# Layer 1's windowed attention: two heads at a time, the band mask added by a matrix product

### What does this kernel compute?

```python
def window_gqa(h_lat, h_ctx, w_qkv, w_o, q_gain, k_gain, sink, cos, sin, ctx_out):
    ...
    s_w = jnp.einsum('bnqhgd,bnkhd->bnhgqk', qb, k_w).astype(jnp.float32) * scale
    s_c = jnp.einsum('bnqhgd,bkhd->bnhgqk', qb, k_c).astype(jnp.float32) * scale
    ...
    valid = (jnp.abs(rel) <= WINDOW)[None] & ((kpos >= 0) & (kpos < L))[:, None, :]
    s_w = jnp.where(valid[None, :, None, None], s_w, NEG_INF)
    sink_b = jnp.broadcast_to(sink_f[None, None, :, :, None, None], s_w.shape[:-1] + (1,))
    n_ctx = k_c.shape[1]
    p = jax.nn.softmax(jnp.concatenate([s_w, s_c, sink_b], axis=-1), axis=-1)
    ...
    o = jnp.einsum('bnhgqk,bnkhd->bnqhgd', p_w, v_w) + jnp.einsum('bnhgqk,bkhd->bnqhgd', p_c, v_c)
    out_l = o.reshape(B, L, B_WIDTH) @ w_o
```

### What does the change do?

A new stage `pairs` takes the place of `soft` in this layer; `soft` stays for the second block. An item is now two heads (one chunk of 128 partitions) and one block of 128 queries: 16 items. Both heads' scores go to the two banks of one PSUM buffer, the mask is added there by a product of an identity matrix with the band table, and no `logits` are written: the maximum and the exponential read PSUM, and the scale is applied in the exponential. The small statistics are done for two heads at once. The value products alternate between the heads for each block of keys. Two rounded tables and the negated sink are made at the start of the stage. The three functions called `pairs` below are those of PE, ACT and DVE, in this order.

```diff
+            def pairs(s):
+                b = s.b
+                waits_of(pe, s)
+                n = B_Q_HEADS // 2 * 2
+                for c in range(2):
+                    pe.matmul(bank[c], con("swap"), gk[:, c, :], start=True, stop=True).then_inc(S["s_swap"], 1)
+                pe.wait_ge(S["s_swapped"], b["s_swapped"] + 2)
+                pe.wait_ge(S["s_tables"], b["s_tables"] + 3)
+                sides = (slice(0, HD), slice(HD, P))
+
+                def scores(i):
+                    hp, q = divmod(i, 2)
+                    kv = 2 * hp // B_GROUP
+                    if i >= 2:
+                        pe.wait_ge(S["s_probs"], b["s_probs"] + 2 * (i - 1))
+                    for side, lanes in enumerate(sides):
+                        pe.matmul(ps[i % 2][:, side, :], gq[lanes, hp, q * P:(q + 1) * P],
+                                  gk[lanes, kv // 2 + (0 if kv % 2 == side else 2), :], start=True, stop=False)
+                    for side in range(2):
+                        last = pe.matmul(ps[i % 2][:, side, 0:SEQ], ident_r, band_r[:, q * SEQ:(q + 1) * SEQ], start=False, stop=True)
+                    last.then_inc(S["s_scores"], 1)
+
+                def turn(i):
+                    for side in range(2):
+                        pe.wait_ge(S["s_attn"], b["s_attn"] + 2 * i + side + 1)
+                        if i:
+                            pe.wait_ge(S["s_copied"], b["s_copied"] + 2 * i + side - 1)
+                        for k in range(4):
+                            last = pe.transpose(ps[2][:, side, k * P:(k + 1) * P], attn[:, side, k * P:(k + 1) * P], con("ident"))
+                        last.then_inc(S["s_turned"], 1)
+
+                def weigh(i):
+                    hp, q = divmod(i, 2)
+                    kv = 2 * hp // B_GROUP
+                    pe.wait_ge(S["s_copied"], b["s_copied"] + 2 * i + 2)
+                    ...
+                    for k in range(4):
+                        for side, lanes in enumerate(sides):
+                            last = pe.matmul(pm[lanes, hp % 2, q * P:(q + 1) * P], gv[:, k, kv * HD:(kv + 1) * HD],
+                                             pair_t[:, 2 * (i % 2) + side, k * P:(k + 1) * P], start=k == 0, stop=k == 3)
+                    if q:
+                        last.then_inc(S["s_chunk"], 1)
+            ...
+            def pairs(s):
+                ...
+                for i in range(n):
+                    r = 2 * (i % 2)
+                    act.wait_ge(S["s_neg"], b["s_neg"] + i + 1)
+                    if i >= 2:
+                        act.wait_ge(S["s_attn"], b["s_attn"] + 2 * (i - 1))
+                    for side in range(2):
+                        nc.scalar.activation(probs[:, r + side, :], ps[i % 2][:, side, :], ACT.Exp, bias=stats[:, 12 + r + side:13 + r + side],
+                                             scale=HD ** -0.5, accum_out=stats[:, 20 + r + side:21 + r + side]).then_inc(S["s_probs"], 1)
+                    act.wait_ge(S["s_shift"], b["s_shift"] + i + 1)
+                    nc.scalar.activation(stats[:, 16 + r:18 + r], stats[:, 16 + r:18 + r], ACT.Exp).then_inc(S["s_sink"], 1)
+                    if i:
+                        copied(i - 1)
+            ...
+            def pairs(s):
+                b, n = s.b, B_Q_HEADS // 2 * 2
+                less_sink = stats[:, 32:32 + B_Q_HEADS]
+                waits_of(dve, s)
+                nc.vector.tensor_copy(ident_r, con("ident")).then_inc(S["s_tables"], 1)
+                nc.vector.tensor_copy(band_r, con("band")).then_inc(S["s_tables"], 1)
+                nc.vector.tensor_scalar(less_sink, vec("sink"), -1.0, None, ALU.mult).then_inc(S["s_tables"], 1)
+                ...
+                def maximum(i):
+                    r = 2 * (i % 2)
+                    dve.wait_ge(S["s_scores"], b["s_scores"] + i + 1)
+                    nc.vector.tensor_reduce(stats[:, 8 + r:10 + r], ps[i % 2][:, :, :], AX, ALU.max).then_inc(S["s_max"], 1)
+                ...
+                def normed(i):
+                    r = 2 * (i % 2)
+                    dve.wait_ge(S["s_rcp"], b["s_rcp"] + i + 1)
+                    for side in range(2):
+                        if i:
+                            dve.wait_ge(S["s_turned"], b["s_turned"] + 2 * i + side - 1)
+                        nc.vector.tensor_scalar(attn[:, side, :], probs[:, r + side, :], stats[:, 28 + r + side:29 + r + side], None,
+                                                ALU.mult).then_inc(S["s_attn"], 1)
+                ...
+                for i in range(n):
+                    if i + 1 < n:
+                        maximum(i + 1)
+                        negative(i + 1)
+                        shift(i + 1)
+                    total(i)
+                    reciprocal(i)
+                    normed(i)
+                    if i >= 3 and i % 2:
+                        chunk_out((i - 3) // 2)
+                chunk_out(n // 2 - 1)
```

More of the change, by code:

```diff
@@ L210, in __init__ @@
                      after=None, mod=None, layer=None, which=None, wi=None, wo=None, dim=None, dest=None, ch0=0, rot=None, cos=None,
-                     sin=None, tiles=None, items=(), scale=None, v=None, out=None, per=None, swap=False,
+                     sin=None, tiles=None, items=(), scale=None, v=None, out=None, per=None,
                      pair=None, i=None, filler=None, steps=(), conv=None, next=None, early=0, runs=(), beside=None, late=None):
@@ L223, in __init__ @@
             self.tiles, self.items, self.scale, self.v, self.i = tiles, items, scale, v, i
-            self.out, self.per, self.swap, self.filler, self.runs, self.steps, self.conv, self.next, self.early = out, per, swap, filler, runs, steps, conv, next, early
+            self.out, self.per, self.filler, self.runs, self.steps, self.conv, self.next, self.early = out, per, filler, runs, steps, conv, next, early
             self.b = Counter(counts)
@@ L339, in value_units, with soft @@
         return Stage("values", run=add(run), tiles=tiles, dest=dest, h=norms[-1])
-    def soft(items, scale, v, out, per, waits, swap=False, filler=None, beside=None):
+    def soft(items, scale, v, out, per, waits, filler=None, beside=None):
         n = len(items)
-        return Stage("soft", items=items, scale=scale, v=v, out=out, per=per, waits=waits, swap=swap, filler=filler, beside=beside).takes(
+        return Stage("soft", items=items, scale=scale, v=v, out=out, per=per, waits=waits, filler=filler, beside=beside).takes(
             s_scores=n, s_masked=n, s_max=n, s_neg=n, s_probs=n, s_sink=n if items[0]["sink"] is not None else 0,
             s_total=n if items[0]["sink"] is not None else 0, s_rcp=n, s_attn=n, s_turned=n,
-            s_copied=n, s_chunk=n // per, s_hi=n // per, s_out=n // per, s_swap=2 if swap else 0, s_swapped=2 if swap else 0)
+            s_copied=n, s_chunk=n // per, s_hi=n // per, s_out=n // per)
     def plan_layer0():
@@ L379, in plan_layer1 @@
         v = value_units(Run("gv", 1, KC, 2 * P, cols_of(b_w_qkv[0], D + B_KV_HEADS * HD, 2 * P), "act"), 4, "gv")
[L380 to L389, removed]
+        s = Stage("pairs", waits=[("head_done", k.b["head_done"] + 1), ("psum_read_act", v.run.f0 + 1)])
+        n = B_Q_HEADS // 2 * 2
+        s.takes(s_swap=2, s_swapped=2, s_tables=3, s_scores=n, s_max=n, s_neg=n, s_shift=n, s_probs=2 * n, s_sink=n, s_total=n,
+                s_rcp=n, s_attn=2 * n, s_turned=2 * n, s_copied=2 * n, s_chunk=n // 2, s_hi=n // 2, s_out=n // 2)
         run = add(Run("gwo", 4, KC, 2 * P, cols_of(b_w_o[0], 0, 2 * P), "dve"))
@@ L513, in build @@
     rot_gain = place("rot_gain", (2, P))
+    ident_r = place("ident_r", (P,), chunk_at + SEQ * 4, F32R)
+    band_r = place("band_r", (2 * SEQ,), chunk_at + SEQ * 4 + P * 4, F32R)
     arena = at[0]
@@ L556, in build @@
     prob2, logits = tmp("prob2", 16, (BOTH,)), tmp("logits", 4, (2, BOTH))
+    pair_t = tmp("pair_t", 12, (4, BOTH))
     lam_t = tmp("lam_t", 12, (2, HD))
@@ L1008, in soft @@
                 waits_of(pe, s)
[L1009 to L1012, removed]
                 def scores(i):
@@ L1048, in soft @@
                         beside(s, i)
+                    if i + 2 < n:
+                        scores(i + 2)
+                    turn(i)
+                    if i:
+                        weigh(i - 1)
+                weigh(n - 1)
+            def pairs(s):
+                b = s.b
+                waits_of(pe, s)
+                n = B_Q_HEADS // 2 * 2
+                for c in range(2):
[26 more added lines that the diff above has]
+                    pe.wait_ge(S["s_copied"], b["s_copied"] + 2 * i + 2)
+                    if q == 0 and hp >= 2:
+                        pe.wait_ge(S["s_out"], b["s_out"] + hp - 1)
+                    for k in range(4):
[4 more added lines that the diff above has]
+                        last.then_inc(S["s_chunk"], 1)
+                scores(0)
+                scores(1)
+                for i in range(n):
```

(64 more changed lines are left out.)

### What does the profiler show before the change?

How to read it: one execution, slowest core, us unless ns; L and a number is a source line. 1 busy time by engine, 2 the same in 40 slices (tenths; PEclk the granted TensorE clock), 3 DMA queues, 4 the chain that set the end, 5 groups by cost and what they waited for, 6 DMA issues and landing times.

```text
span 3035.8 us, 43779 instructions
## 1 busy us (share of the span) xinstructions
PE 2852.6 (94%) x18162; PEld 2545.6 (84%) x18162; DVE 2008.9 (66%) x2974; ACT 1177.2 (39%) x1580; POOL 524.1 (17%) x400
## 2 busy tenths in 40 slices
PE   4999999979999999999999999888989998989999
PEld 3888887749888888888857999887989997989999
DVE  3767754476767667465676656985566779755665
ACT  4212254474222242222645334444444444453443
POOL 0200100010101111010000112991000049800000
PEclk8999999999999999999989999999999999999999
DMA  7645532203556444453303656453466664425565
GB/s 245 183 153 185 182 103 72 68 1 100 180 174 191 146 146 147 133 167 112 117 1 84 181 168 180 120 154 95 140 174 180 171 170 119 140 90 187 153 175 146
DMA packets 593174, 427.39 MB, mean 141 GB/s; under 512 B 16848, under 2 KB 571088, under 8 KB 592720
## 3 DMA queue, kind: packets, MB, share of 16 engines
q1 hardware_dynamic: 592976, 424.59, 47.2%
HBM read 423.50 MB, written 1.05 MB: 140 GB/s over the span
## 4 chain that ended last, share of the span: by engine, by line
PE 69%; POOL 12%; DVE 8%; ACT 5%; DMA 3%; issue 2%; SPq 0%; ACTq 0%; DVEq 0%; POOLq 0%
PE ps L721 20%; PE ps L723 20%; PE ps L722 20%; POOL cb_product L2407 6%; DVE w_lo L1651 3%; POOL cb_sum L2413 3%; ACT w_hi L1181 3%; PE pm L1039 1%; PE ps L1019 1%; DMA raw<-in_w_in 1%; POOL cc_product L2407 1%; PE ps L1027 1%; DVE tap_t L2356 1%; PE ps L942 1%; PE ps L941 1%
## 5 line engine op out<-in xcount | busy, mean ns | idle before, releaser
L721 PE MATMUL ps<-h_hi,w_hi 128*128 128x256 f32 (+1 forms) x3744 | 1197.6, 320 | 62.4 <-DVE h_lo L1775 24.9
L722 PE MATMUL ps<-h_lo,w_hi 128*128 128x256 f32 (+1 forms) x3744 | 1187.3, 317 | 0.0
L723 PE MATMUL ps<-h_hi,w_lo 128*128 128x256 f32 (+1 forms) x3744 | 1186.7, 317 | 0.0
L1651 DVE TENSOR_TENSOR w_lo<-raw,w_hi 128x2048 fp32r<-128x2048 f32 (+2 forms) x376 | 811.5, 2159 | 351.1 <-ACT w_hi L1181 348.4
L721 PEld LDWEIGHTS ps<-h_hi,w_hi 128*128 128x128 f32 x3744 | 725.0, 194 | 117.5 <-issue 40.1
L1181 ACT CAST w_hi<-raw 128x2048 fp32r<-128x2048 f32 (+2 forms) x376 | 631.1, 1679 | 454.5 <-PE ps L723 296.6
L722 PEld LDWEIGHTS ps<-h_lo,w_hi 128*128 128x128 f32 x3744 | 725.4, 194 | 43.8 <-issue 0.5
L723 PEld LDWEIGHTS ps<-h_hi,w_lo 128*128 128x128 f32 x3744 | 724.7, 194 | 43.3
L2380 POOL TENSOR_TENSOR act_lo<-sil,act_hi 128x512 fp32r<-128x512 f32 (+1 forms) x132 | 159.7, 1210 | 1917.1 <-DVE act_hi L1895 1367.4
L721 PE MATMUL ps<-act_hi,w_hi 128*128 128x256 f32 (+1 forms) x1122 | 367.8, 328 | 1.1 <-DVE w_lo L1651 1.0
L722 PE MATMUL ps<-act_lo,w_hi 128*128 128x256 f32 (+1 forms) x1122 | 366.5, 327 | 0.0
(11 more groups left out here) (276 smaller groups left out, 2994.3 us busy)
## 6 DMA issues: line engine op xcount, KB each, us to landing
chunk_w<-in_ada_t SPq DMA_DIRECT2D x128, 512.0 KB, 3.4
raw<-in_w_in SPq DMA_DIRECT2D x62, 1024.0 KB, 5.4
raw<-in_ffn_pre_wi SPq DMA_DIRECT2D x88, 512.0 KB, 5.3
raw<-in_ffn_post_wi SPq DMA_DIRECT2D x88, 512.0 KB, 5.2
raw<-in_ffn_pre_wo SPq DMA_DIRECT2D x32, 704.0 KB, 4.6
raw<-in_ffn_post_wo SPq DMA_DIRECT2D x32, 704.0 KB, 4.7
raw<-in_w_ffn_gate SPq DMA_DIRECT2D x44, 512.0 KB, 4.0
raw<-in_w_ffn_up SPq DMA_DIRECT2D x44, 512.0 KB, 5.3
```

Source lines behind the costliest of these rows:

```text
L721: pe.matmul(o, hi, x_hi[:, k, tok], start=k == 0, stop=False)
L722: pe.matmul(o, hi, x_lo[:, k, tok], start=False, stop=False)
L723: return pe.matmul(o, weights(w_lo[u.low], u, k, m * P, P), x_hi[:, k, tok], start=False, stop=k == u.run.kc - 1)
L1651: nc.vector.tensor_tensor(w_lo[u.low][:, 0:n], whole[:, 0:n], w_hi[u.slot][:, 0:n].bitcast(F32), ALU.subtract).then_inc(lo_ready, 1)
```

### What were the times without the change?

| what | us |
|---|---|
| median of 3 runs (3038.63, 3030.77, 3027.99) | 3030.77 |
| the profiled execution's own time | 3037.48 |
| its span in the trace | 3035.8 |
| PE busy in the span | 2852.6 (94%) |
| DVE busy in the span | 2008.9 (66%) |
| ACT busy in the span | 1177.2 (39%) |
| first `swap` product of this attention, start in the span | 1518.09 |

### What happened to the run time?

The kernel now needs 1.0% less time.

The kernel with pairs of heads took 2997.54 us (median of 4 runs, 2996.2 to 3004.05) beside 3029.38 us for the kernel before (4 runs, 3025.42 to 3038.63): ratio 0.9895, 95% interval 0.9879 to 0.9911, so 27 to 37 us less, 31.8 us by the medians. The profiled execution itself took 2996.51 us; its span is 2994.8 us.

The account below looks back on a forecast made before the run. TensorE was taken to bound the attention; scores, values, transposes and identity products sum to about 3.6 us a pair, 3.75 with waits, so 16 x (5.32 - 3.75) = 25 us saved. Predicted 3006 us, range 2997 to 3020.

Parts of the forecast that it names:

- the bound: In this attention TensorE sets the pace: 2.66 us for one head's block of 128 queries, with no gap between products.
- move everything behind the attention forward: Weights are already on the chip (DMA share 0.00), so time saved in this attention should move everything behind it forward.
- The scores of two heads: In the attention, a pair's score products on the two partition halves overlap: 1.06 us instead of 2.10.
- The value products: In the attention, a pair's value products on two 64-column halves overlap: 1.02 us instead of 2.04, shown by no row.
- The identity products: In each pair, two identity products of 256 columns add about 0.3 us on TensorE, an estimate.
- the period of a pair: In the attention, one pair takes 3.75 us instead of 5.32; over 16 pairs this saves 25 us.
- The transposes of two heads: In each pair, the transposes on TensorE stay at 1.18 us.
- exposed waits: In each pair, some exposed waits raise the TensorE sum of about 3.6 us to 3.75 us.
- VectorE was put at 3.2 us a pair: In the attention, VectorE loses two 0.42 us passes per head and shares small operations: about 4.5 to 3.2 us a pair.
- The table copies: At the start of the stage, the table copies hide behind the swap products.
- The last pair: At the end of the attention, the longer last pair costs about 1 us.
- The strongest way to a slower kernel: TensorE with gaps gets half clock in the attention: 7.2 us a pair, 30 us lost, 3061 us; slower overall 0.04.

### Why was the prediction right, and what was mis-sized?

The main cause of the gain is that TensorE works for two heads at once. It set the pace before, and after the change one pair of heads takes 3.40 us where two single heads took 5.32 us: 16 x 1.92 = 30.7 us, beside 31.8 us measured (interval 27 to 37 us). With only the order of products changed, so that the scores overlapped no more and the values only by half, and everything else of the change kept, the kernel took 3034.25 us beside 3034.33 us for the kernel before: nothing of the gain was left that could be measured, where the period of 5.12 us would have left 3 us.

- The prediction named the bound, TensorE without gaps at 2.66 us for a head's block of 128 queries, and that was right: in the run just named VectorE's work was as light as in the changed kernel, and nothing was won.
- What was saved was to move everything behind the attention forward, and it did: from the first dense product behind it to the end the trace after shows 1411.4 us, the two traces of the kernel before 1418.6 and 1415.6 us.
- The scores of two heads, on the two halves of the partitions, were to cost 1.06 us together, read from layer 0's attention; the trace after shows 1.05 us. With one head's scores behind the other's the kernel took 3022.61 us beside 3034.33 us before, a ratio of 0.9965 where the changed kernel has 0.9895.
- The value products, in two halves of 64 columns, were expected to overlap in the same way without a row that showed it. They did: 1.03 us a pair, and 2.04 us with transposes put between the heads; that kernel took 3014.62 us beside 3034.29 us before. This step carried about half of the forecast saving on nothing but an expectation, so that it held was in part luck. The Trainium skill, page "TensorEngine Tiling (Array Packing)", section "Overview", gives up to twice the speed where a dimension is 64 or less; 2.10 to 1.05 us for the rows and 2.04 to 1.03 us for the columns agree.
- The identity products were put at 0.3 us; the trace shows 0.35 us.
- The step that was off is the period of a pair, 3.75 us where 3.40 us was measured, and it is a matter of size, the mechanism stood. Two terms of it were too high. The transposes of two heads were taken as twice 0.59 us, 1.18 us; eight in a row take 0.97 us, since the second four cost only 0.38 us. And 0.15 us was added for exposed waits, of which TensorE has none in the steady stretch. So 25 us were forecast where the period gives 30.7 us. The predicted 3006 us lay 8.5 us above the measured 2997.54 us, and the measured time lies only half a microsecond inside the range, which began at 2997 us.
- VectorE was put at 3.2 us a pair; it is busy 3.01 us of 3.40. That is close enough that the place of the mask matters: with the mask added by VectorE again the period was 3.92 us, TensorE waited for VectorE, and the kernel took 3008.36 us beside 3034.33 us.
- The table copies were to hide behind the swap products: the trace shows them at 1520.39 to 1521.04 us, and the first swap products run from 1520.41 us. The last pair was to cost 1 us more; from the last transposes to the first dense product 2.92 us pass instead of 2.48, 0.44 us more.
- The strongest way to a slower kernel, a halved clock because TensorE has gaps, did not come: in the steady stretch it has no gaps, and the granted clock there is 1.00. Half clock shows only at the start of the attention, where the kernel before has it too.

### What carries over to other kernels?

Where TensorE is busy without gaps on products that fill only 64 rows or 64 columns of the array, look for two such products that are independent and issue them alternately on opposite halves; the busy share does not show this reserve (it was 60.00 of 60 us before), the shapes in the profile's rows do (`64*128` and `128*64` beside `128*128`). Put no full-array product between them, and batch such products behind the pairs. When the pace falls, ask at once which engine is next: here VectorE was so near that a mask of 0.75 us had to leave it for 0.35 us on TensorE.

### What did the runs show of the hardware?

Products on two column halves need not alternate one by one to overlap. With one head's eight records issued before the other's eight, the sixteen took 1.52 us, between 1.03 us alternating and 2.04 us kept apart, and up to six records were at work in 0.1 us in the middle, against two or three at the ends. The Trainium skill, page "TensorE: Matmul & The Clock Gate", section "Part 3: Packing small matmuls — row/col tiling", says that matmuls start and end strictly in program order; eight records of one half take 1.02 us, so if the second head's first had started only after the first head's last, the sixteen would have needed nearly 2 us, as an estimate. The measurement speaks against that order here. No record in the trace says to which head it belongs, but the sixteen starts form two series, each about 0.11 us apart as with one head alone, and the second series begins 0.49 us after the first, when three records of the first are still to start.

A change between half-array and full-array products costs something: the two identity products took 0.35 us in a row behind the scores. With the scores one after the other, the one between two score products took 0.31 us, and the one between a score product and the transposes, which fill the whole array too, 0.23 us. The Trainium skill, page "TensorEngine Tiling (Array Packing)", section "Tiling Modes", says that a change of the tiling mode drains TensorE; the 0.18 to 0.19 us more for two further changes agrees.

The granted clock at the start of this attention fell to half (1.2 of the levels 1.2 and 2.4 GHz) about the end of a wait of TensorE for the last keys:

```profile
1518.09 3.78 PE L1011 MATMUL ps<-gk,con_sb 128*128 128x512 f32 x4 [4.34 <-DVE gk L1955]
```

The wait was 4.34 us in both traces of the kernel before, but the time at half clock behind it was not the same: without a break from about 1517 to 1541 us in one, from about 1520 to 1524 and from about 1531 to 1541 us in the other. A pair of single traces can differ by more than the change explains: the spans of before and after lie 41.0 us apart, the medians 31.8 us. Of the 41.0 us, 36.1 lie in the attention, where its start at half clock counts too, and 7.2 behind it, while the stretch ahead of it was 2.3 us longer after; why those two stretches differ stays open.
